# Finer interleaving of projections with the block inverse and the state steps of a two-stage transformer kernel

**Profile.** How to read it: one execution, slowest core, us unless ns; L and a number is a source line. 1 busy time by engine, 2 the same in 40 slices (tenths; PEclk the granted TensorE clock), 3 DMA queues, 4 the chain that set the end, 5 groups by cost and what they waited for, 6 DMA issues and landing times.

```text
span 1040.0 us, 21726 instructions
## 1 busy us (share of the span) xinstructions
PE 1016.9 (98%) x9135; PEld 934.5 (90%) x9135; DVE 747.8 (72%) x1188; ACT 571.0 (55%) x841; POOL 70.5 (7%) x177
## 2 busy tenths in 40 slices
PE   9999999999999999999999999889999999999997
PEld 8778999999977999999998998779899899998885
DVE  5879677788877966787889967756778566555445
ACT  5775575444666558444468674125345456575333
POOL 8600000000000000011140000000000000000000
PEclk9999999999999999999999998989999999999999
DMA  9656554455664545448787440001355355555652
GB/s 326 178 182 176 153 156 129 145 176 178 196 181 129 154 136 158 126 151 240 160 206 203 123 153 24 24 22 47 118 174 179 126 157 181 178 184 184 196 187 81
DMA packets 73553, 160.57 MB, mean 154 GB/s; under 512 B 6917, under 2 KB 16320, under 8 KB 73456
## 3 DMA queue, kind: packets, MB, share of 16 engines
q1 hardware_dynamic: 70304, 150.59, 46.8%
q0 software_dynamic: 2832, 8.06, 4.0%
q10 hardware_dynamic: 320, 0.53, 0.1%
HBM read 158.11 MB, written 1.05 MB: 153 GB/s over the span
## 4 chain that ended last, share of the span: by engine, by line
PE 86%; DVE 6%; ACT 3%; DMA 2%; issue 2%; ACTq 0%; POOL 0%; DVEq 0%; POOLq 0%
PE psum L470 23%; PE psum L472 22%; PE psum L471 22%; PE psum L883 2%; PE psum L1034 2%; DMA ring<-in_w_in 2%; PE psum L872 1%; DVE ring_lo L1388 1%; PE psum L724 1%; PE psum L702 1%; ACT ring_hi L2446 1%; DMA ring<-in_w_branch 1%; DVE arena L1574 1%; PE psum L1308 1%; PE psum L716 1%
## 5 line engine op out<-in xcount | busy, mean ns | idle before, releaser
L1388 DVE TENSOR_TENSOR ring_lo<-ring,ring_hi 128x1024 fp32r<-128x1024 f32 (+4 forms) x291 | 342.7, 1195 | 174.3 <-ACT ring_hi L2446 172.7
L2446 ACT ACTIVATE ring_hi<-ring 128x1024 fp32r<-128x1024 f32 (+4 forms) x291 | 297.7, 1034 | 268.9 <-PE psum L472 247.4
L470 PE MATMUL psum<-hT,ring_hi 128*128 128x256 f32 x904 | 258.5, 286 | 0.5 <-DVE hT L1748 0.5
L472 PE MATMUL psum<-hT,ring_lo 128*128 128x256 f32 x904 | 255.6, 283 | 0.0
L471 PE MATMUL psum<-hT,ring_hi 128*128 128x256 f32 x904 | 255.2, 282 | 0.0
L470 PEld LDWEIGHTS psum<-hT,ring_hi 128*128 128x128 f32 x904 | 172.4, 191 | 3.0 <-issue 2.4
L471 PEld LDWEIGHTS psum<-hT,ring_hi 128*128 128x128 f32 x904 | 172.4, 191 | 0.0
L472 PEld LDWEIGHTS psum<-hT,ring_lo 128*128 128x128 f32 x904 | 172.4, 191 | 0.0
L470 PE MATMUL psum<-ring_hi,hT 128*128 128x512 f32 (+4 forms) x416 | 156.0, 375 | 1.9 <-DVE ring_lo L1388 1.1
L472 PE MATMUL psum<-ring_hi,hT 128*128 128x512 f32 (+4 forms) x416 | 151.9, 365 | 0.0
L471 PE MATMUL psum<-ring_lo,hT 128*128 128x512 f32 (+4 forms) x416 | 151.6, 364 | 0.0
(11 more groups left out here) (461 smaller groups left out, 1353.5 us busy)
## 6 DMA issues: line engine op xcount, KB each, us to landing
ring<-in_w_in SPq DMA_DIRECT2D x104, 512.0 KB, 3.6
ring<-in_w_ff SPq DMA_DIRECT2D x64, 512.0 KB, 3.5
ring<-in_w_branch SPq DMA_DIRECT2D x24, 512.0 KB, 3.3
ring<-in_w_out SPq DMA_DIRECT2D x24, 512.0 KB, 3.5
ring<-in_w_in SPq DMA_DIRECT2D x24, 384.0 KB, 3.3
ring<-in_w_xkv SPq DMA_DIRECT2D x16, 512.0 KB, 3.8
ring<-in_w_in SPq DMA_DIRECT2D x8, 528.0 KB, 4.1
ring<-in_w_xq SPq DMA_DIRECT2D x8, 512.0 KB, 4.1
```

Of the source, the lines that this page charges most:

```text
L470: mm(b, lhs[0], rhs[0], start=start, stop=False, **how)
L472: return mm(b, lhs[1], rhs[0], start=False, stop=stop, **how)
L1388: V.tensor_tensor(chunk_view(ring_lo, RAW, c), chunk_view(ring, RAW, c), plain(chunk_view(ring_hi, RING_HI, c)), ALU.subtract).then_inc(ev ...
L2446: AC(chunk_view(ring_hi, RING_HI, c), chunk_view(ring, RAW, c), ACT.Copy).then_inc(ev("whi_ready"), 1)
```

**Old kernel.**

| what | before |
|---|---|
| median of 3 runs | 1038.01 us (1037.69 to 1040.87) |
| profiled execution: its own time, its span | 1041.72 us, 1040.0 us |
| TensorE matmuls busy | 1016.9 us (98%), 9135 instructions |
| VectorE busy | 747.8 us (72%) |
| ScalarE busy | 571.0 us (55%) |
| granted TensorE clock, mean | 0.99 of full speed |
| chain that ended last | TensorE 86%, VectorE 6%, ScalarE 3%, DMA 2%, issue 2% |

**Computes.**

```python
h = rmsnorm(x, norm_mix_w)
(na_q, na_k, na_v, ml_q, ..., gd_q, gd_k, gd_v, gd_z, gd_b, gd_a) = split(h @ w_in)
# local attention: per query a window of keys and a relative bias
p = softmax(q @ k_win + bias); y_na = p @ v_win
# gated delta rule, chunks of 64, both directions
t = solve_triangular(a + eye, eye)          # the block inverse
u = t @ (v * beta); wk = t @ (kb * exp(gc))
def step(state, xs):                        # 4 chunks, one after the other
    v_new = u_c - w_c @ state
    o = qd_c @ state + a_c @ v_new
    state = state * exp(gl_c) + ks_c.T @ v_new
x = x + concat([y_na, y_ml, y_gd]) @ w_out
# memory attention: keys and values of mem do not depend on x
kk, vv = split(rmsnorm(mem) @ w_kv)
```

**Change tried.** The last column slot's chunks are cut at the row tile and its last half stands between the two halves of inverse level 1. The memory's key products yield after each column tile; one tile stands between the halves of each of levels 2 to 5, others between levels and other products. Local attention's scores for row tile 0 move behind the inverse, those for row tile 1, and the turning of the probabilities, in among the state steps; their products with the values come after the last step. VectorE's and ScalarE's lists are put in the order that answers to this. Arithmetic and loads stay the same.

```diff
-            def T_steps(tag, rhs, tiles=4):
+            def T_steps(tag, rhs, tiles=4, by_tile=False, ready=None):
 
                 names = [(*tag, g) for g in range((tiles + 1) // 2)]
                 banks = hold(names)
                 for c in range(CHUNKS):
+                    if ready:
+                        ready(c)
                     w = take_chunk()
                     for f in range(tiles):
                         b = banks[f // 2][:, (f % 2) * S:(f % 2 + 1) * S]
@@ -629,6 +633,8 @@
                                         start=(k == 0 and f % 2 == 0), stop=(k == KD - 1), skip_group_check=True)
                         if c == CHUNKS - 1 and (f % 2 or f == tiles - 1):
                             filled(m, (*tag, f // 2))
+                        if by_tile and f < tiles - 1:
+                            yield c
                     if c < CHUNKS - 1:
                         chunk_used(m)
                     else:
...
             p2(4, {0: scaled_key_turns, 3: key_products(0)})
-            p2(5, {0: key_products(1), 1: query_products})
-
-            turn[0] += 6
-            memory_rows()
-            p2_copied(1, 2)
...
 
-            def inverse_level(k):
+            def inverse_level(k, between=None):
 
                 for t in range(T):
                     copied(pe, *[("inv0", t, z) if k == 1 else ("ty", k - 1, t, z) for z in range(2)])
@@ -1046,6 +1042,8 @@
                     crossed(("tx", k, t), lambda c, odd: (c ^ odd, c, c ^ odd),
                             (lambda c, odd, d, p, q: gd_ao[q, t, d, p, :] if odd else gd_a[q, t, d, 2 * p, :],
                              lambda c, odd, d, p, q: gd_invT[q, t, c, 1 - d, p, :]), lambda d: d)
+                if between:
+                    between()
                 for t in range(T):
...
+            def inverse_begun():
+
+                turn[0] += 6
+                memory_rows()
+                p2_copied(1, 2)
+                for t in range(T):
+                    turns(("mlT", t), [proj2[:, t, C_MLQ + k * P:C_MLQ + (k + 1) * P] for k in range(4)])
+                memory_turns(0, 1)
+                pe.wait_ge(ev("inv0_ready"), 1)
...
+            last_columns = cols_steps(("p2", 5), hT, by_row=True)
+            for stage in (None, key_products(1), None, query_products, None, inverse_begun):
+                next(last_columns)
+                if stage:
+                    stage()
+            next(last_columns)
+
             def window_heads():
...
+            def tiles(steps, n):
+                for _ in range(n):
+                    next(steps)
+
+            keys = T_steps(("xk", 0), hT, by_tile=True, ready=lambda c: copied(pe, ("memT", c)))
+            inverse_level(1, lambda: next(last_columns))
             memory_turns(2, 3)
             memory_maxima()
             window_heads()
-            copied(pe, *[("memT", g) for g in range(4)])
-            keys = T_steps(("xk", 0), hT)
-            next(keys)
-            inverse_level(2)
-            next(keys)
-            inverse_level(3)
+
+            inverse_level(2, lambda: tiles(keys, 1))
+            tiles(keys, 2)
+            inverse_level(3, lambda: tiles(keys, 1))
             memory_scores()
+            tiles(keys, 2)
+            inverse_level(4, lambda: tiles(keys, 1))
             memory_states()
-            inverse_level(4)
-            copied(pe, *[("naT", t, q) for t in range(T) for q in range(2)])
-            window_scores(0)
-            next(keys)
+            tiles(keys, 1)
+            inverse_level(5, lambda: tiles(keys, 1))
             memory_products(0)
+            tiles(keys, 2)
             memory_products(1)
-            inverse_level(5)
-            window_scores(1)
-            run(keys)
-            held.update(where[("xk", 0, g)][0] for g in range(2))
             delta_decays()
             delta_factors(0)
             delta_factors(1)
-            let_go([("xk", 0, g) for g in range(2)])
-
-            window_turns(0)
-            window_turns(1)
-            for t in range(T):
-                copied(pe, *[("napT", t, q) for q in range(3)])
+            copied(pe, *[("naT", t, q) for t in range(T) for q in range(2)])
+            window_scores(0)
+            copied(pe, *[(n, t, d) for n in ("gu2", "gw") for t in range(T) for d in range(2)])
...
-            keys, values = T_steps(("xk", 1), hT), cols_steps(("xv", 0), hT)
+            more_keys, values = T_steps(("xk", 1), hT, by_tile=True), cols_steps(("xv", 0), hT)
             state_write(0, 0)
             state_write(0, 1)
-            next(keys)
+            run(keys)
             state_read(1, 0)
             state_read(1, 1)
-            next(keys)
+            window_turns(0)
             state_write(1, 0)
             state_write(1, 1)
-            next(keys)
+            window_scores(1)
             state_read(2, 0)
             state_read(2, 1)
-            next(keys)
+            tiles(more_keys, 4)
             state_write(2, 0)
             state_write(2, 1)
-            copied(pe, ("napv", 0), ("napv", 1))
-            mixed_turns("na", 0, 3)
-            next(values)
+            window_turns(1)
             state_read(3, 0)
             state_read(3, 1)
-            pe.wait_ge(ev("mlstm_mixed"), 1)
-            mixed_turns("ml", 3, 5)
-            next(values)
-
+            tiles(more_keys, 4)
             copied(pe, ("ws", 3, 0), ("ws", 3, 1))
             for t in range(T):
...
+            window_values(0)
+            window_values(1)
+            run(more_keys)
+            next(values)
+            next(values)
+            copied(pe, ("napv", 0), ("napv", 1))
+            mixed_turns("na", 0, 3)
+            pe.wait_ge(ev("mlstm_mixed"), 1)
+            mixed_turns("ml", 3, 5)
             run(values)
...
-            lo_until(40)
+            lo_until(39)
             memory_low(0)
             memory_low(1)
             running_maxima()
+            window_mask(0)
             inverse_level(1, 0)
             inverse_level(1, 1)
             memory_low(2)
@@ -2231,64 +2249,60 @@
             mlstm_decays()
             copied(dve, *[("p2", i, t, 0) for i in (1, 2) for t in range(T)])
             mlstm_values()
-            dve.wait_ge(ev("zt_ready"), 1)
-            vf(V.scalar_tensor_tensor(out=z2, in0=zt, scalar=1.0, in1=z2, op0=ALU.add, op1=ALU.mult), "dve")
-            window_mask(0)
-            window_mask(1)
-            lo_until(41)
+            lo_until(40)
             inverse_level(2, 0)
             inverse_level(2, 1)
             mlstm_keys()
+            dve.wait_ge(ev("zt_ready"), 1)
+            vf(V.scalar_tensor_tensor(out=z2, in0=zt, scalar=1.0, in1=z2, op0=ALU.add, op1=ALU.mult), "dve")
+            copied(dve, *[("naT", t, q) for t in range(T) for q in range(2)])
             scaled_keys(0)
-            lo_until(42)
             inverse_level(3, 0)
             inverse_level(3, 1)
             mlstm_scores()
-            mlstm_states()
+            window_mask(1)
             inverse_level(4, 0)
             inverse_level(4, 1)
+            mlstm_states()
             scaled_keys(1)
-            window_maxima(0)
-            lo_until(43)
+            lo_until(41)
+            inverse_level(5, 0)
+            inverse_level(5, 1)
             mlstm_gathered(0)
             mlstm_gathered(1)
-            inverse_level(5, 0)
-            inverse_level(5, 1)
-            window_maxima(1)
             mlstm_out()
-            dve.wait_ge(ev("w_ready"), 1)
-            vf(V.tensor_tensor(z2, z2, bc(gd_w, 1, T), ALU.mult))
-
             copied(dve, *[(n, t, d) for n in ("gu2", "gw") for t in range(T) for d in range(2)], "gdec2")
             vf(V.memset(gd_st[:, 0, :, :, :], 0.0))
             new_values(0, 0)
             new_values(0, 1)
-            lo_until(44)
+            lo_until(42)
+            window_maxima(0)
             new_state(0, 0)
             new_state(0, 1)
-            window_out()
             new_values(1, 0)
             new_values(1, 1)
+            lo_until(43)
             new_state(1, 0)
-            lo_until(45)
             new_state(1, 1)
-            lo_until(46)
+            window_maxima(1)
             new_values(2, 0)
             new_values(2, 1)
+            lo_until(44)
             new_state(2, 0)
-            lo_until(47)
             new_state(2, 1)
-            lo_until(48)
-            low_mixed("na", 0, 3)
+            dve.wait_ge(ev("w_ready"), 1)
+            vf(V.tensor_tensor(z2, z2, bc(gd_w, 1, T), ALU.mult))
             new_values(3, 0)
             new_values(3, 1)
-            lo_until(49)
+            lo_until(45)
+            delta_out(0)
+            delta_out(1)
+            lo_until(46)
+            head_norm(gd_o, GNH, 640, z2, "mixed_ready")
+            window_out()
+            lo_until(50)
+            low_mixed("na", 0, 3)
             low_mixed("ml", 3, 5)
-            delta_out(0)
-            lo_until(50)
-            delta_out(1)
-            lo_until(51)
```

(81 more changed lines are left out.)

**Predicted.** TensorE's order of work was taken to set the end, with at most some 16 us to win from idle time and low clock. Gains of 9.6 us against 3.5 us of new waits gave 6 us less: 1032 us, range 1023 to 1039.

**Effect.** About level: a run takes 0.39% more time than it did.

The changed kernel takes 1042.42 us (median of 6 runs, 1041.78 to 1044.26) against 1038.49 us before (6 runs, 1037.35 to 1040.87). The ratio is 1.0039, with a 95% interval of 1.0025 to 1.0052: slower by 3.9 us. Its profiled execution took 1042.44 us, with a span of 1040.7 us.

The account below looks back on a forecast made before the run.

Parts of the forecast that it names:

- The cost of the state steps: State steps: maxima ahead of the first new state, turned probabilities behind six exponentials (3.4 us); 3.5 us of new waits.
- this way to a slower kernel: State steps, serial TensorE-VectorE chain, lose covering chunks to waiting score work: 8 us against 5.6 won, about 1040.5 us; slower 0.13.
- The clock, 4 us of 7.7: Around the inverse, low clock costs about 7.7 us of busy time; denser work avoids half the dips: 4 us won.
- Tiles between the halves of a level: Inverse: four key tiles between halves cover 2.6 us at 0.64 a tile, level 1's half slot about 1 more.
- the scores' leaving the inverse: Inverse level 5: exponentials no longer stand ahead of its copies on ScalarE, pieces of 0.57 us; 2 us won.
- The half slot in level 1: Inverse level 1: the half slot between its halves covers about 1 us more than the four key tiles.

**Why the prediction was wrong.**

The forecast was 1032 us, 6 us faster; measured was 1042.42 against 1038.49. The main cause is that local attention's scores, moved in among the state steps, bring their chain of maxima and exponentials and their four PSUM banks with them, and TensorE waits there for both. From the end of the inverse to the end of the output projection the kernel takes 105.5 us where before, with the scores' own 8.7 us added, it takes 96.3: a loss of 9.2 us, against 6.2 won in the inverse. TensorE's waits there add up to 10.2 us, and to 1.9 before. The scores' move alone, with the inverse's products left whole, took 1045.69 us (four runs, the lowest 1041.20). Moving two groups to other banks, with nothing else changed, brought the kernel to 1038.97 us, level with before (ratio 0.9999), and exponentials of a quarter of the width brought it to 1039.16.

- **The cost of the state steps, 3.5 us, was mis-sized, and this decided the sign.** It measured 9.2 us. The prediction counted the maxima ahead of the first new state and the turned probabilities behind six exponentials. It missed that products with no need of the scores would wait as well: a state read 1.32 us and the key tiles 2.70 us, for banks that the scores held, and the turned probabilities 1.81 us for the bank of the key products, which ScalarE emptied only after two weight chunks (1.99 us). The bank of each product could have been counted from the program before any run. With the two groups on other banks 3.3 of the 9.2 us went. The 5.9 that stayed are more than the 3.5 too: the state read still waited 1.3 us, and the key tiles 2.13 us for VectorE's new values, which stand behind the maxima. The prediction had named this way to a slower kernel, a serial chain that loses its cover to work which itself waits, at 8 us lost against 5.6 won; that is near the measured 9.2 and 6.2, but it gave slower a chance of 0.13.
- **The clock, 4 us of 7.7 (7.6 by its own rows), gave nothing that the traces show.** The first trace of before was of an execution of 1041.72 us, 3.2 us above its median, and lost 7.6 us of busy time to dips between 600 and 770 us. A second trace, at 1038.32 us, lost 2.6 us, as much as the changed kernel's. Most of the dips to be won back were those of one long execution. The Trainium skill, page "TensorE: Matmul & The Clock Gate", "What's actually happening", calls the number of slow matmuls at a kernel's start "run-variable"; the two traces of before show the same of dips in the middle, 7.6 and 2.6 us.
- **Tiles between the halves of a level, 3.6 us, and the scores' leaving the inverse, 2 us, came to about the sum forecast, 6.2 us for 5.6.** With the scores moved and the products left whole, levels 2 to 5 took 57.9 us against 61.4 before, and with the tiles 55.2: 3.5 us for the scores and 2.7 for the tiles. How the 6.2 us divide is not settled, since traces of one order of work differ by over 2 us in this stretch (61.4 and 63.8, 54.8 and 52.5). With tiles, but scores left in place, the kernel took 1040.82 us against 1039.25 of before in the same comparison, with 3.2 us of wait of its own making, so it does not settle it either. The waits for the scores were real: before, TensorE had waited 1.51 us for exponentials and 1.30 us for VectorE's gathering of the matrix memory's outputs, behind the scores' maxima. In the changed kernel the wait for exponentials and the ScalarE waits between halves are gone, but single waits of 2.33 and 1.10 us with no releaser stand in levels 3 and 5. A tile costs more alone: its six matmuls hold TensorE for 0.90 us from their start to that of the next product, where the 24 of a chunk take 3.1, under 0.8 a tile; the prediction had 0.64. The half slot in level 1, put at 1 us of the 3.6, won nothing: the inverse starts sooner and waits 1.14 us for VectorE, 26.5 us against 26.2.

With the stretches as measured, 6.2 won, 0.3 and 9.2 lost, the sum is 3.3 us slower, where 3.9 was measured. What stays open: with moved banks the loss of 5.9 us in the state steps still takes the whole gain of the inverse. Making VectorE's new values ahead of the maxima left the kernel at 1038.76 us, with 1.68 us of wait before the last turned probabilities in place of most of the 2.13; no other order was tried.

**What to carry to other kernels.**

When work moves into a serial stage, count its PSUM banks and how long each is held, and name for every product behind it which bank it opens and who empties that one: here products that needed nothing of the scores waited for them too. Where the holders already take all banks, no other numbering helps. Cover that stage with work that needs no other engine; here a softmax was no cover, since it brought a chain of its own. Before granted clock is put into a sum, look where the traced execution stands among the untraced times: here 3.2 us above the median went with 5 us of dips. Before two traces are set against each other stretch by stretch, count in each what the other does elsewhere, and take a second trace of one kernel to see by how much a stretch varies: here by over 2 us in the inverse and by under 0.1 us in the state steps of before.

**What the runs showed of the hardware.**

Waits called "issue" in the dense small products of the inverse, up to 2.33 us, had no releaser: the changed kernel's VectorE was idle 1.66 us at the same time, waiting for TensorE. The DMA view of 652.2 to 652.6 us, where that wait begins, holds one packet of a queue that loads instructions:

```profile
q8 instruction: 1, 0.02, 14.6%
```

In 604 to 701 us the second trace of before had 4.1 us of such waits, and the change 3.7 in 604 to 683; the kernel with the new values ahead of the maxima, whose order is that of the moved banks there, had 1.0, and that of the moved banks 3.8. So they vary between executions. That instruction loading limits the densest stretches would fit the packet at 652 us. Against it, around a wait of 1.17 us that ends at 670.89 us in the second trace of before, no packet of any queue stands in 669 to 671.5 us. No run here isolated it, so the cause is open.
